# Layer 0's attention two heads at a time on the two halves of the array, with its output feature-major, and layer 1's value projection 512 columns at a time

### Which function is being tuned?

```python
def block_attention(q, k, v):            # q (b, lq, 2, 4, 64), blocks of 128 queries
    scale = d ** -0.5
    def one(qblk):
        s = jnp.einsum("bqkgd,btkd->bkgqt", qblk, k).astype(F32) * scale
        p = jax.nn.softmax(s, axis=-1).astype(v.dtype)
        return jnp.einsum("bkgqt,btkd->bqkgd", p, v)
...
def mixer_ab(...):                       # layer 0
    q, k, v, z, xbc, dt = jnp.split(h @ w_in, [o1, o2, o3, o4, o5], axis=-1)
    q = rmsnorm(q.reshape(b, l, ATT_HEADS, ATT_HEAD_DIM), q_gain)
...
    att = block_attention(q.reshape(b, l, 2, 4, 64), k_all, v_all)
...
    out = jnp.concatenate([att, y], axis=-1) @ w_out
def mixer_c(...):                        # layer 1
    q, k, v, g = jnp.split(h @ w_in, [RET_QK_WIDTH, 2 * RET_QK_WIDTH, 2 * RET_QK_WIDTH + RET_V_WIDTH], axis=-1)
```

### Which lines change?

Attention goes through 20 pairs, a block of queries and two heads, one of each key head. The two heads' scores are matmuls over array rows 0 to 63 and 64 to 127, issued in turn, and fill two pairs of PSUM banks. The probabilities are divided by their sum by GpSimd, before they are transposed; the scale of the scores is put into the gain of q, and the maximum is negated by the reduction. The values are now the weights, 64 columns of the array for each head, and the transposed probabilities, 128 columns, the moving operand, so that the output of four pairs stands feature-major in one bank. ScalarE copies one head's transposed probabilities, VectorE the other's. The twenty transposes of the output go away, and the first two panels of the output projection are loaded in the order of rows that fits. The scores of a pair start when the exponentials of the pair before are done. In layer 1 the values of a head are made 512 columns at once, half of the features after the other, in five PSUM banks, which are copied at the end; TensorE waits ahead of them until both pairs of banks are free, and no more behind them.

```diff
-        att_tok = sb("att_tok", [P, TT, ATT_W])
+        attT = sb("attT", [P, 4, N])
...
-        probs, pT = sb("probs", [P, 2, N]), sb("pT", [P, 2, N])
+        probs, pT = sb("probs", [P, 2, 2, N]), sb("pT", [P, 2, N])
...
+        V_BANKS = [acc[:, t, :] for t in range(4)] + [mix[:, 3, :]]
...
-        units = [(t, h) for t in range(TT) for h in range(NH)]
+        pairs = [(t, i) for t in range(TT) for i in range(4)]
+        NP = len(pairs)
+        parts = [2 if t == 0 else 3 for t, i in pairs]
+        turned = lambda p: sum(parts[:p])
+        q_of = lambda g, p: qT[HD * g:HD * g + HD, pairs[p][1], tok(pairs[p][0])]
...
-                    panel(w_in[:, :, bass.ds(h * DV + j * W + 2 * D, W)])
+                    panel(w_in[:, j * KT // 2:(j + 1) * KT // 2, bass.ds(h * DV + 2 * D, DV)], DV)
...
-                eng.transpose(accf[:, t * P:(t + 1) * P], qkv[:, t, ATT_W:ATT_W + KV_W], ident[:, :])
-            eng.transpose(accf[:, N:N + PAST], kc[:, :], ident[:, :]).then_inc(S["kT_made"], pe.up("kT_made"))
+                eng.transpose(mixf[:, t * P:(t + 1) * P], qkv[:, t, ATT_W:ATT_W + KV_W], ident[:, :])
+            eng.transpose(mixf[:, N:N + PAST], kc[:, :], ident[:, :]).then_inc(S["kT_made"], pe.up("kT_made"))
             for t in range(TT):
-                if pe.due("qT_sb", 2):
-                    eng.wait_ge(S["qT_sb"], pe.now("qT_sb", 2))
+                if t == 4:
+                    eng.wait_ge(S["qT_by_dve"], 1)
                 for j in range(4):
-                    last = eng.transpose(acc[:, 2 + t % 2, j * P:(j + 1) * P], qkv[:, t, j * P:(j + 1) * P], ident[:, :])
+                    last = eng.transpose(acc[:, t % 4, j * P:(j + 1) * P], qkv[:, t, j * P:(j + 1) * P], ident[:, :])
                 last.then_inc(S["qT_made"], pe.up("qT_made"))
-            eng.wait_ge(S["qT_sb"], pe.now("qT_sb"))
-            U = len(units)
-            for i in range(U + 2):
-                if i < U:
-
-                    t, h = units[i]
-                    b, g = i % 2, h // 4
-                    if pe.due("exp_done", 2):
-                        eng.wait_ge(S["exp_done"], pe.now("exp_done", 2))
-                    q = qT[HD * g:HD * g + HD, h % 4, tok(t)]
-                    spans = [(0, N_CTX, 0)] if t == 0 else [(0, 512, P), (512, P, P + 512)]
-                    for at, n_, k0 in spans:
-                        last = mm(mixf[:, 1024 * b + at:1024 * b + at + n_], q, kT[HD * g:HD * g + HD, k0:k0 + n_],
+            eng.wait_ge(S["kT_sb"], pe.next("kT_sb"))
+            eng.wait_ge(S["qT_by_dve"], 3)
+            eng.wait_ge(S["qT_by_act"], 2)
+
+            def scores_of(p):
+
+                t, i = pairs[p]
+                if p:
+                    eng.wait_ge(S["exp_done"], 2 * p)
+                spans = [(0, N_CTX, 0)] if t == 0 else [(0, 512, P), (512, P, N)]
+                for at, n, k0 in spans:
+                    for g in range(2):
+                        last = mm(mixf[:, 1024 * g + at:1024 * g + at + n], q_of(g, p), kT[HD * g:HD * g + HD, k0:k0 + n],
                                   start=True, stop=True)
-                    last.then_inc(S["scores"], pe.up("scores"))
-                if 1 <= i <= U:
-
-                    t, h = units[i - 1]
-                    b = (i - 1) % 2
-                    eng.wait_ge(S["exp_done"], i)
-                    if pe.due("att_read", 2):
-                        eng.wait_ge(S["att_read"], pe.now("att_read", 2))
-                    for m in range(1 if t == 0 else TT):
-                        last = eng.transpose(accf[:, 1024 * b + m * P:1024 * b + (m + 1) * P],
-                                             probs[:, b, m * P:(m + 1) * P], ident[:, :])
+                        if at or t == 0:
+                            last.then_inc(S["scores"], pe.up("scores"))
+
+            def att_of(p):
+
+                t, i = pairs[p]
+                eng.wait_ge(S["pT_by_act"], p + 1)
+                eng.wait_ge(S["pT_by_dve"], turned(p + 1) - (p + 1))
+                if t and i == 0:
+                    eng.wait_ge(S["att_read"], t)
+                for m in range(1 if t == 0 else TT):
+                    for g in range(2):
+                        cols = slice(HD * g, HD * g + HD)
+                        if t == 0:
+                            v = qkv[:, 0, ATT_W + KV_W:QKV_W]
+                        else:
+                            v = qkv[:, m + 1, ATT_W + KV_W:QKV_W] if m < LT else vc[:, :]
+                        last = mm(acc[cols, 3, i * P:(i + 1) * P], v[:, cols], pT[:, g, m * P:(m + 1) * P],
+                                  start=(m == 0), stop=(t == 0 or m == LT))
+                if i == 3:
+                    last.then_inc(S["att_made"], pe.up("att_made"))
+
+            def turn_of(p):
+
+                t, i = pairs[p]
+                for g in range(2):
+                    eng.wait_ge(S["scaled"], 2 * p + g + 1)
+                    for m in range(1 if t == 0 else 4):
+                        last = eng.transpose(acc[:, g, m * P:(m + 1) * P], probs[:, p % 2, g, m * P:(m + 1) * P], ident[:, :])
                     last.then_inc(S["pT_made"], pe.up("pT_made"))
-                if i >= 2:
-
-                    t, h = units[i - 2]
-                    b, g = i % 2, h // 4
-                    eng.wait_ge(S["pT_sb"], pe.next("pT_sb"))
-                    vs = [qkv[:, t_, ATT_W + KV_W + HD * g:ATT_W + KV_W + HD * g + HD] for t_ in ([0] if t == 0 else range(1, TT))]
-                    if t:
-                        vs.append(vc[:, HD * g:HD * g + HD])
-                    for m, v in enumerate(vs):
-                        last = mm(accf[:, 1024 * b + 768:1024 * b + 768 + HD], pT[:, b, m * P:(m + 1) * P], v,
-                                  start=(m == 0), stop=(m == len(vs) - 1))
-                    last.then_inc(S["att_made"], pe.up("att_made"))
-
-            eng.wait_ge(S["att_read"], U)
-            eng.wait_ge(S["exp_done"], U)
+                if t:
+                    for g in range(2):
+                        last = eng.transpose(acc[:, 2, g * P:(g + 1) * P], probs[:, p % 2, g, 4 * P:], ident[:, :])
+                    last.then_inc(S["pT_made"], pe.up("pT_made"))
+
+            for p in range(NP + 2):
+                if p < NP:
+                    scores_of(p)
+                if p >= 2:
+                    att_of(p - 2)
+                if 1 <= p <= NP:
+                    turn_of(p - 1)
+
+            eng.wait_ge(S["att_read"], TT)
+            eng.wait_ge(S["exp_done"], 2 * NP)
...
-            for t in range(TT):
-                if pe.due("aT_read", 2):
-                    eng.wait_ge(S["aT_read"], pe.now("aT_read", 2))
-                for j in range(ST):
-                    last = eng.transpose(acc[:, 2 + t % 2, j * P:(j + 1) * P], att_tok[:, t, j * P:(j + 1) * P], ident[:, :])
-                last.then_inc(S["aT_made"], pe.up("aT_made"))
             eng.wait_ge(S["s_out_ready"], 1)
-
-            eng.wait_ge(S["aT_read"], TT)
-            eng.wait_ge(S["h_ready"], pe.next("h_ready"))
             for j in range(2):
                 s = next_job()
                 for c in range(4):
-                    tile_a(s, h_hi, h_lo, ST, c * P, 2 * W)
+                    tile_a(s, h_hi, h_lo, ST, c * P, 2 * W, came="h_ready" if j == c == 0 else None)
...
+                for r in range(2):
+                    eng.wait_ge(S[f"acc_free{r}"], pe.now(f"acc_free{r}"))
                 for j in range(2):
                     s = next_job()
                     for t in range(TT):
-                        tile_b(s, t)
-                eng.wait_ge(S["acc_free0"], pe.now("acc_free0"))
-                eng.wait_ge(S["acc_free1"], pe.now("acc_free1"))
+                        for k in range(KT // 2):
+                            x, cols = j * KT // 2 + k, slice(k * DV, (k + 1) * DV)
+                            for n, (a, w) in enumerate(((h_hi, w_hi[s]), (h_hi, w_lo[s]), (h_lo, w_hi[s]))):
+                                last = mm(V_BANKS[t], a[:, x, tok(t)], w[:, cols],
+                                          start=(x == 0 and n == 0), stop=(x == KT - 1 and n == 2))
+                        if j == 1:
+                            last.then_inc(S["v_made"], pe.up("v_made"))
+                    if j == 0:
+                        last.then_inc(S["v_half"], pe.up("v_half"))
...
+                eng.wait_ge(S["v_in"], pe.next("v_in"))
                 states(0)
-                eng.wait_ge(S["v_in"], pe.next("v_in"))
...
+            act(kT[:, :], mixf[:, 0:N + PAST], ACT.Copy).then_inc(S["kT_sb"], ac.up("kT_sb"))
+            for t in (3, 4):
+                eng.wait_ge(S["qT_made"], t + 1)
+                ins = act(qT[:, :, tok(t)], acc[:, t % 4, :].rearrange("p (j n) -> p j n", j=4), ACT.Copy)
+                ins.then_inc(S["qT_by_act"], ac.up("qT_by_act"))
+            for p in range(NP + 2):
+                if p < NP:
+                    n = N_CTX if pairs[p][0] == 0 else N
```

(148 more changed lines are left out.)

3 lines of the change are left out of this document (1 added, 2 removed).

### What did one profiled run look like?

How to read it: one execution, slowest core, us unless ns; L and a number is a source line. 1 busy time by engine, 2 the same in 40 slices (tenths; PEclk the granted TensorE clock), 3 DMA queues, 4 the chain that set the end, 5 groups by cost and what they waited for, 6 DMA issues and landing times.

```text
span 2287.6 us, 32960 instructions
## 1 busy us (share of the span) xinstructions
PE 2168.8 (95%) x13583; PEld 1950.2 (85%) x13583; DVE 1068.7 (47%) x1758; ACT 535.9 (23%) x718; POOL 30.0 (1%) x60
## 2 busy tenths in 40 slices
PE   6999999888899999999899999999999899999997
PEld 4997778446799999999895987978969899999997
DVE  5375333787822432432642733634526623424335
ACT  2223111241222122122231222222212321121121
POOL 0000000000000000000000001001000000000000
PEclk7996555897899999999899999999999899999998
DMA  7310000342434334333231321312211222222311
GB/s 245 96 58 1 0 1 1 111 147 79 129 111 147 98 105 147 105 99 101 83 101 37 101 74 38 101 56 67 76 60 47 56 74 73 81 82 69 81 55 47
DMA packets 217633, 185.30 MB, mean 81 GB/s; under 512 B 10865, under 2 KB 206897, under 8 KB 217521
## 3 DMA queue, kind: packets, MB, share of 16 engines
q1 hardware_dynamic: 213600, 172.27, 24.4%
q0 software_dynamic: 3616, 11.29, 1.5%
q10 hardware_dynamic: 305, 0.10, 0.0%
HBM read 176.42 MB, written 7.21 MB: 80 GB/s over the span
## 4 chain that ended last, share of the span: by engine, by line
PE 89%; DVE 6%; ACT 3%; issue 1%; DMA 0%; DVEq 0%; SPq 0%; ACTq 0%
PE acc L510 58%; PE acc L536 7%; PE mix L666 4%; PE acc L689 3%; PE acc L863 2%; PE acc L878 2%; PE mix L565 2%; PE acc L677 2%; PE acc L523 1%; PE mix L854 1%; PE acc L740 1%; PE mix L544 1%; PE mix L580 1%; DVE h_lo L1313 1%; PE mix L573 1%
## 5 line engine op out<-in xcount | busy, mean ns | idle before, releaser
L510 PE MATMUL acc<-h_hi,w_hi 128*128 128x320 f32 x2144 | 496.1, 313 | 20.8 <-DVE h_lo L1313 6.3
L510 PE MATMUL acc<-h_lo,w_hi 128*128 128x320 f32 x2144 | 491.2, 310 | 0.0
L510 PE MATMUL acc<-h_hi,w_lo 128*128 128x320 f32 x2144 | 490.8, 310 | 0.0
L510 PEld LDWEIGHTS acc<-h_hi,w_hi 128*128 128x128 f32 x2144 | 358.9, 189 | 36.8 <-issue 31.2
L1241 DVE TENSOR_TENSOR w_lo<-raw,w_hi 128x2048 fp32r<-128x2048 f32 x112 | 256.8, 2293 | 252.4 <-ACT w_hi L935 248.4
L935 ACT ACTIVATE w_hi<-raw 128x2048 fp32r<-128x2048 f32 x112 | 214.5, 1915 | 654.5 <-PE acc L510 649.5
L510 PEld LDWEIGHTS acc<-h_hi,w_lo 128*128 128x128 f32 x2144 | 360.8, 189 | 0.0
L510 PEld LDWEIGHTS acc<-h_lo,w_hi 128*128 128x128 f32 x2144 | 360.7, 189 | 0.0
L1653 DVE TENSOR_TENSOR gu<-silu_g,acc 128x640 f32<-128x640 f32 x44 | 36.1, 822 | 417.7 <-PE acc L510 408.2
L1335 DVE SCALAR_TENSOR_TENSOR xT<-acc,mod,xT 128x128 f32<-128x128 f32 (+2 forms) x288 | 108.9, 434 | 138.3 <-PE acc L510 136.6
L510 PE MATMUL acc<-gu_hi,w_hi 128*128 128x320 f32 x704 | 160.6, 309 | 0.7 <-DVE gu_lo L1662 0.7
(11 more groups left out here) (272 smaller groups left out, 2484.0 us busy)
## 6 DMA issues: line engine op xcount, KB each, us to landing
raw<-in_l_w_in_dram SPq DMA_DIRECT2D x64, 512.0 KB, 4.4
ada_raw<-in_l_w_ada_dram SPq DMA_DIRECT2D x52, 512.0 KB, 4.6
raw<-in_l_w_gate_dram SPq DMA_DIRECT2D x44, 512.0 KB, 4.1
raw<-in_l_w_up_dram SPq DMA_DIRECT2D x44, 512.0 KB, 5.3
raw<-in_l_w_ada_dram SPq DMA_DIRECT2D x34, 512.0 KB, 4.6
raw<-in_l_w_down_dram SPq DMA_DIRECT2D x32, 512.0 KB, 4.5
raw<-in_l_w_out_dram SPq DMA_DIRECT2D x24, 512.0 KB, 4.6
raw<-in_l_w_down_dram SPq DMA_DIRECT2D x16, 384.0 KB, 3.7
```

The source lines that it names most:

```text
L510: last = mm(acc[:, 2 * r + b, 0:HALF], w[:, k * cols + col:k * cols + col + P], x[:, k, b * HALF:(b + 1) * HALF], start=(k == 0 and n == 0 ...
```

### How long did it take before?

| | before |
|---|---|
| median of 3 runs | 2292.01 us (2290.91 to 2293.41) |
| profiled execution, its own time | 2289.92 us |
| its span in the profile | 2287.6 us |
| TensorE (PE) busy | 2168.8 us, 95% of the span |
| VectorE (DVE) busy | 1068.7 us, 47% |
| ScalarE (ACT) busy | 535.9 us, 23% |
| GpSimd (POOL) busy | 30.0 us, 1% |
| mean granted clock of TensorE | 0.922 |

### Faster or slower?

Faster: a run takes 4.7% less time than it did.

| | before | after |
|---|---|---|
| median | 2291.46 us | 2184.26 us |
| ratio, 95% interval | | 0.9529 (0.951 to 0.9548) |
| profiled execution, its own time | 2289.92 us | 2183.06 us |
| span in the profile | 2287.6 us | 2181.5 us |
| TensorE busy | 2168.8 us | 2034.6 us |

The granted clock (PEclk in the rows) is given as the profile prints it, as a share of TensorE's full speed: 1.00 is called full clock here, 0.50 half clock.

The account below looks back on a forecast made before the run. The prediction took TensorE's scores, transposes and values to set the attention's pace, 183 us before. Savings of 90 (attention), 5 (output's transposes) and 8 (layer 1), about 103 us, gave 2189 us, range 2155 to 2230.

Parts of the forecast that it names:

- the join: Ahead of layer 0's output projection: the output's transposes go, 5.0 us busy and 2.9 idle, saving some 5 us.
- layer 1: Values of layer 1's heads: 28.81 us lose perhaps 2 us a head, 8 in all, with half as many matmuls.
- the attention's term: Sample's attention: 16 pairs at 5.8 us make 93 us instead of 183, 90 us less.
- The array is fuller than before, so I expect the clock to rise in part.: TensorE in the sample's attention: a partly higher clock brings a pair from about 7 us to 5.8.
- If the halves work at the same time, a pair's scores cost 2.43 us.: Attention scores of two heads on both array halves: 2.43 us a pair instead of 4.86.
- 2.1 to 2.3: Attention values of a pair, 128 columns streamed for two heads at once: 2.1 to 2.3 us instead of 4.06.
- GpSimd's division stays hidden while two of them take less than 4 us.: Attention's division on GpSimd: adds no time if two divisions take less than 4 us.
- 5.8 us a pair: Sample's attention with the clock risen in part: 5.8 us for two heads, 93 us for 16 pairs.
- the 7 us at the old clock: Sample's attention at an unchanged clock: scores, values and transposes about 7 us a pair, 112 us for 16 pairs, 71 less.

### Why was the prediction right?

The forecast was 2189 us, within 2155 to 2230; the kernel took 2184.26. The three stages came out near their terms (attention 92 against 90, the join 5 against 5, layer 1 9 against 8), but the attention's term was right by errors that cancel, which is luck. Of its 92.45 us, 6.0 were gained ahead of the sample's first scores (201.25 us before, 195.28 after), in the prompt's heads, for which the sum had no term. The sample's part took 98.5 us instead of 185.0, where 93 instead of TensorE's 183 was said: 16 times the measured 5.68 is 90.9, and the rest is the start and the end of the stage.

**The main cause is TensorE's clock in the sample's attention: 1.00 instead of 0.50.** Before, the engine was busy for 169.36 of 169.90 us there, at a granted clock of 0.50 throughout. After, it is at 1.00 from 198.6 us to 290.7, just ahead of the last pair's values, though it works only 62.99 of these 92.10 us. Here an engine with hardly a pause stayed at the low level and one with pauses held the high one, so that its busy time does not tell its level. What this was worth was measured without the new products: with both of them in their old form, and the order of work as in the change, the kernel took 2200.27 us and two heads 5.83 us; with the old order as well (scores, values and transposes of one head, then of the other) it took 2281.66 us and two heads 11.64. Of the 107 us about 80 hang on that. These two runs were executed once each. Against chance speaks that the kernel before had a mean clock of 0.919 to 0.923 in all twelve executions whose clock is on record, and the changed kernel 0.961 or 0.962 in the three that took 2183 to 2184 us.

**"The array is fuller than before, so I expect the clock to rise in part."** That a fuller array lifts the clock was the author's estimate, and no run shows it. The clock rose fully, and did so without a fuller array too. With both heads' scores on one half of the array it came to 1.00 (2187.12 us), with the values in their old 64-column form too (2191.88), and with both old as well. With both old and the old order, putting the ten transposes of two heads in one piece, and nothing else, brought 2281.66 down to 2202.73 us, and the clock from 0.50 to 1.00 behind 225.6 us; whether that piece lifts the clock, or the scores and values that then stand without transposes between them, is not told apart. An 11 us piece of scores on 64 rows, put into the kernel before, lifted nothing (2301.78 us, with the clock at 0.50 in it and behind it). In the changed kernel itself the clock rose at 198.6 us, 0.8 us behind the scores of the sample's first pair on both halves and before any piece of ten transposes; that those scores alone are enough was not tried. So the order of work decides, and what in it releases the clock stays open.

**"If the halves work at the same time, a pair's scores cost 2.43 us."** They do: two heads take 2.44 us at half clock, where one took 2.43, and 1.28 at full, against 2.35 for two heads on one half at full clock. The last pair's values came to 2.41 us at half clock where 2.1 to 2.3 was said. But these terms carry little of the result: all that the new forms of both products save is 16 us (2200.27 against 2184.26).

**"GpSimd's division stays hidden while two of them take less than 4 us."** This is the step that failed. Two take 3.76 us, under the bound, and yet they stand in the chain of every pair. The bound, the author's estimate, looked at GpSimd's time alone, and not at what lets it start: in VectorE's order the reciprocals of a pair stand behind the copies of the pair before, and those wait for the transposes of what GpSimd has just divided. So the ring is 3.76 + 0.67 + 0.69 + 0.33 + 0.14 and some hand-overs, 5.68 us, while the exponentials have been ready for over 2 us. With the reciprocals moved ahead of the copies a pair took 4.04 us and the kernel 2158.81; with no division at all 4.02 and 2154.96, in a single execution.

**5.8 us a pair** was the author's estimate for a clock that rises in part, under the 7 us at the old clock. No run shows the term; what the runs showed in its place is 5.68: a clock at 1.00, and a ring that took 1.6 us of it back (4.04 with the reciprocals moved), 25 us in all.

**The join** lost its twenty transposes and gave 5.2 us, as the estimate of 5 had it: from the scan's last product to the first of the output projection it is 4.21 us instead of 9.41. The scan ahead of it took 0.35 us longer, which leaves 4.85.

**Layer 1** gained 9.41 us where 8 was said. From one head's values to the next head's it is 157.42 us instead of 159.88. Of these 2.46 us the values give 1.32 (27.49 against 28.81, with 120 instructions instead of 240, so 11 ns for each that went), where 2 was said. A pause of 1.03 us between one head's output projection and the next head's first product, which the chain before shows and the chain after does not, gives 1.0; no term of the sum held it, and its cause is not shown. The wait for the banks moved, as was said, but is no shorter: 0.71 us behind the values before, 1.01 ahead of them after.

### What carries over to other kernels?

A stage in which TensorE was busy for 169.36 of 169.90 us ran at half clock here: read the granted clock of the stretch before counting its work, since the same matmuls cost 11.64 or 5.83 us by their order alone. When work moves to another engine, write down the ring that it closes, with what each engine does ahead in its own order, and not only the engine's time: two short reciprocals in the wrong place cost 25 us. And where a forecast lies between two levels of the clock, say which level, for a right total can hide two wrong terms.

### What did the runs show of the hardware?

- The same matmuls on the same data ran at a granted clock of 0.50 in one order and at 1.00 in another. With scores, values and transposes of each head in turn it was 0.50 from 198 to 384 us; with the ten transposes of two heads in one piece it was 0.50 from 215 to 225.6 us, where the second such piece had just ended, and 1.00 from there to 300 us. TensorE was busy without a pause at both, for 10.60 of 10.60 us and 74.40 of 74.40. A piece of 10.96 us of scores on 64 rows, put into the kernel before, did not lift it: 0.50 from the start of the piece, 200.97 us, to 395.
- The two row halves ran at the same time even where all of one half's matmuls were issued ahead of the other's: 1.29 us at full clock for 8 instructions, where two heads on one half took 2.35. One head's scores alone took 1.27 us (4 instructions), so that the other half's must have run beside them.
- GpSimd's multiplication of 128x640 float32 by a value for each partition, in place, took 1885 ns, and 604 ns for 128x128.
